# Decoder layer, middle norm: the diagonals of the inverse roots move from ScalarE to GpSimd

## What was changed

The function `diagonal` moves from ScalarE's program to GpSimd's, as a multiplication of the identity by the column of inverse roots. Only the middle norm has both halves, so only it is touched. On GpSimd it stands ahead of the addition of tile `i`, for tile `i - 3`; the last three diagonals follow the last addition. The three weight sums of the MLP's first product, which stood behind the additions of steps 5, 6 and 7, now follow one each behind the diagonals 6, 7 and 8. The first weight transform stays behind the addition of step 4. `QT` is 8 and `NT` is 9.

```diff
--- before.py
+++ after.py
@@ -511,14 +511,6 @@
         if use == 0:
             nc.scalar.activation(st[:, 1, NT - 1:NT], M.one[:, 0:1], ACT.Sqrt, scale=1.0)
 
-        def diagonal(i):
-            n = toks(i)
-            act.wait_ge(invb, i + 1)
-            if i >= 2:
-                act.wait_ge(bkd, b0 + i - 1)
-            nc.scalar.activation(diag[0:n, i % 2, 0:n], M.ident[0:n, 0:n], ACT.Copy, scale=st[0:n, 3, i:i + 1])\
-              .then_inc(dgr, 1)
-
         def square_back(i):
             n = toks(i)
             if front is None:
@@ -532,8 +524,6 @@
                                  scale=1.0 / D).then_inc(rtb, 1)
 
         for i in range(NT + PLAG):
-            if front is not None and back is not None and i >= PLAG:
-                diagonal(i - PLAG)
             if front is not None and (0 if use == 2 else norm.early) <= i < NT:
                 norm.square(act, i)
             if back is not None and LAG <= i < NT + LAG:
@@ -544,13 +534,27 @@
     if front is not None:
         @block.gpsimd
         def _(pool):
+            def diagonal(i):
+                n = toks(i)
+                pool.wait_ge(invb, i + 1)
+                if i >= 2:
+                    pool.wait_ge(bkd, b0 + i - 1)
+                pool.tensor_scalar(diag[0:n, i % 2, 0:n], M.ident[0:n, 0:n], st[0:n, 3, i:i + 1], None, ALU.mult)\
+                    .then_inc(dgr, 1)
+
             for i in norm.by_pool:
                 t = norm.order[i]
+                if back is not None and i >= PLAG:
+                    diagonal(i - PLAG)
                 norm.wait_read(pool, i)
                 wait_x(pool, M, t, 1 + use)
                 pool.tensor_tensor(x_tile(M, t), x_tile(M, t), norm.tmp_of(i), ALU.add).then_inc(norm.added, 1)
                 if feed is not None:
                     feed.begin_pool(pool, i)
+            if back is not None:
+                for i in range(NT - PLAG, NT):
+                    diagonal(i)
+                    feed.end_pool(pool, i)
 
     @block.vector
     def _(dve):
@@ -2817,8 +2821,10 @@
     def begin_pool(self, pool, i):
         if i == 4:
             self.transform_weights(pool, 0, "IT A11", 0)
-        if i in (5, 6, 7):
-            self.weight_sum(pool, 0, 0, i - 5)
+
+    def end_pool(self, pool, i):
+
+        self.weight_sum(pool, 0, 0, i - (QT + 1 - 3))
 
 
     def transform_weights(self, pool, g, what, p, second=False):
```

## The computation

```python
def rms_norm(x, w):
    xf = x.astype(jnp.float32)
    y = xf * lax.rsqrt(jnp.mean(xf * xf, axis=-1, keepdims=True) + EPS)
    return (y * w.astype(jnp.float32)).astype(x.dtype)

def finish(x, y_gla, y_nsa, w_out, norm_mix_post, norm_ffn_pre, norm_ffn_post, w_ff_up, w_ff_down):
    y = jnp.concatenate([y_gla, y_nsa], axis=-1) @ w_out
    x = x + rms_norm(y, norm_mix_post)          # front half of the middle norm
    h = rms_norm(x, norm_ffn_pre)               # back half of the middle norm
    u = jnp.square(jax.nn.relu(h @ w_ff_up))
    return x + rms_norm(u @ w_ff_down, norm_ffn_post)
```

## The kernel as it stood

| | us |
|---|---|
| measured, median of 3 (lowest to highest) | 1840.18 (1836.72 to 1841.26) |
| profiled execution, its own time | 1834.97 |
| its span | 1833.1 |
| PE busy | 1735.2 (95%) |
| VectorE busy | 1090.4 (59%) |
| GpSimd busy | 822.2 (45%) |
| ScalarE busy | 575.1 (31%) |

### Profiler output for the unedited kernel

The page is one execution under the profiler, slowest core; times in us unless marked ns, Lnnn a source line. Parts: engine busy times, 40 slices in busy tenths (PEclk is TensorE's granted clock), DMA queues, the critical chain, the costliest instruction groups (busy, mean ns, idle before and its releaser), DMA issues.

```text
span 1833.1 us, 26097 instructions
## 1 busy us (share of the span) xinstructions
PE 1735.2 (95%) x9958; PEld 1403.3 (77%) x9958; DVE 1090.4 (59%) x2064; ACT 575.1 (31%) x1202; POOL 822.2 (45%) x636
## 2 busy tenths in 40 slices
PE   8999999878999979999999988999999999999997
PEld 6888888764555557777767877888888888888886
DVE  5232110546766555565543038888689768977897
ACT  3311211347887744454541042220111011000202
POOL 3221221324454432222111239794677667666853
PEclk9999999989999989999998998999999999999999
DMA  5011222033000077666554142102011201220105
GB/s 148 24 47 52 72 50 70 24 113 107 7 7 10 10 288 284 218 248 247 206 178 152 40 150 92 46 24 92 24 46 47 70 23 47 70 69 2 46 1 185
DMA packets 89349, 166.52 MB, mean 91 GB/s; under 512 B 21617, under 2 KB 55065, under 8 KB 80969
## 3 DMA queue, kind: packets, MB, share of 16 engines
q1 hardware_dynamic: 78968, 97.73, 16.6%
q0 software_dynamic: 9216, 67.11, 10.1%
q10 hardware_dynamic: 1040, 0.00, 0.0%
HBM read 148.35 MB, written 20.66 MB: 92 GB/s over the span
## 4 chain that ended last, share of the span: by engine, by line
PE 62%; DVE 9%; issue 4%; POOL 2%; ACT 1%; DMA 1%; DVEq 0%; POOLq 0%; ACTq 0%
PE PS L2899 31%; PE PS L2015 8%; PE PS L312 5%; PE PS L1819 4%; PE PS L1804 4%; PE PS L1832 4%; DVE Z L2959 2%; DVE Z L2919 1%; PE PS L2025 1%; DVE srow L2919 1%; PE PS L2148 1%; PE PS L2033 1%; POOL Z L1663 1%; POOL X L551 1%; PE PS L2185 1%
## 5 line engine op out<-in xcount | busy, mean ns | idle before, releaser
L2959 DVE TENSOR_TENSOR Z<-PS,Z 128x516 f32<-128x516 f32 x432 | 289.6, 687 | 129.8 <-PE PS L2899 129.4
L2899 PE MATMUL PS<-srow,misc 128*128 128x258 f32 x560 | 135.3, 385 | 5.6 <-DVE Z L2959 5.6
L2899 PE MATMUL PS<-Z,X 128*128 128x258 f32 x584 | 136.9, 381 | 1.6 <-DVE Z L2959 1.6
L2015 PE MATMUL PS<-Z 128*128 128x256 f32 x512 | 129.5, 390 | 0.0
L1542 POOL DMA_INDIRECT Z<-in_cache_nsa_kv,idx x48 | 49.3, 1026 | 169.0 <-ACT X L2219 99.8
L2899 PEld LDWEIGHTS PS<-Z,X 128*128 128x128 f32 x584 | 110.8, 190 | 18.1 <-DVE Z L2959 2.0
L2899 PEld LDWEIGHTS PS<-srow,misc 128*128 128x128 f32 x560 | 107.2, 192 | 21.9 <-DVE Z L2959 6.0
L1125 DVE TENSOR_TENSOR Z<-PS,Z 128x516 f32<-128x516 f32 x27 | 18.8, 696 | 166.7 <-PE PS L312 166.7
L2899 PE MATMUL PS<-srow,X 128*128 128x258 f32 x480 | 113.3, 380 | 0.0
L2015 PEld LDWEIGHTS PS<-Z 128*128 128x128 f32 x512 | 92.1, 192 | 20.9 <-issue 10.8
L2913 ACT ACTIVATE Z<-Z 128x2064 f32<-128x2064 f32 x16 | 30.8, 1924 | 243.9 <-DVE Z L2959 243.9
(11 more groups left out here) (464 smaller groups left out, 4079.0 us busy)
## 6 DMA issues: line engine op xcount, KB each, us to landing
X<-in_w_ff_down SPq DMA_DIRECT2D x12, 1024.0 KB, 5.4
ring<-in_w_in SPq DMA_DIRECT2D x9, 1024.0 KB, 5.3
X<-in_x_prompt SPq DMA_DIRECT2D x8, 1024.0 KB, 8.5
ring<-in_w_ff_up SPq DMA_DIRECT2D x8, 1024.0 KB, 5.4
Z<-in_w_ff_up SPq DMA_DIRECT2D x8, 1024.0 KB, 5.4
out_y_prompt<-X SPq DMA_DIRECT2D x16, 512.0 KB
Z<-in_w_ff_down SPq DMA_DIRECT2D x4, 1024.0 KB, 5.0
X<-out_y_prompt SPq DMA_DIRECT2D x4, 1024.0 KB, 5.7
```

The source lines that it names most:

```text
L2015: last = nc.tensor.matmul(product(kind, v), w, x, start=(j == 0), stop=(j == 7))
L2899: last = nc.tensor.matmul(M.PS[:, N_.bank(n, e) + c, 0:HB], x[:, k, c * P:(c + 1) * P], y[:, k, :], start=e in (M1, M2, M5) and k == 0, st ...
L2959: nc.vector.tensor_tensor(N_.part(out, e), N_.view(n, e), N_.part(old, e), ALU.add).then_inc(N_.dve, 1)
```

## Measured

Run time went up by 0.69%.

| | before | changed |
|---|---|---|
| median us (lowest to highest), 6 runs each | 1837.85 (1831.80 to 1841.26) | 1850.81 (1845.83 to 1853.26) |
| ratio, 95% interval | | 1.0069 (1.0050 to 1.0088) |
| profiled execution, its own time | 1834.97 | 1848.74 |
| its span | 1833.1 | 1847.0 |

The account below looks back on a forecast made before the run. The middle norm's ring over four engines was taken to bound where the change acts, with PE nearly never idle afterwards; 7.7 us of lateness plus 0.6 for misses and clock gave 8.3 us, hence 1848.5 us, range 1844.5 to 1852.5.

Parts of the forecast that it names:

- forecast of "slower": Sign of the whole kernel's change: slower given chance 0.83, same 0.13, faster 0.04.
- The first turn back: Middle norm, PE: waits behind GpSimd's three residual additions and a 0.6 us diagonal, starts near 1088.6, 3.0 us late.
- The third: Third turn back: waits behind scale, addition, first weight transform and its diagonal, near 1098.9 for 1093.03, 5.9 us late.
- the fifth: Fifth turn back: repeats the third's wait without the transform, near 1107.9 for 1100.26, 7.7 us late.
- The ring: Middle norm over four engines: PE turns back only with the diagonal, front's next tile only behind that; lateness reaches 7.7 us.
- The clock term: 0.6 us added for misses and for a PE clock that more idle time may lower.
- The time of 1848.5 us: Predicted time of the changed kernel, with 8.3 us as the summed loss; range 1844.5 to 1852.5.
- everything behind the fifth turn back keeps its lateness: From the fifth turn back VectorE and PE set the pace as before, so everything behind keeps 7.7 us.
- The displaced weight sums: GpSimd behind the last addition: last sum done near 1123.5, S2 ends near 1148.7, PE needs it at 1149.3.
- The other side: PE's order hides the late diagonals and ScalarE's two on the chain, 0.8 us, are won: 1839.4 us; faster 0.04.

## Review

### Why the forecast of "slower" held, and why it was too small

The main cause of the 13.0 us: three turns back of PE (of the first, third and fifth tile) wait for a diagonal that GpSimd forms only behind a residual addition of 2.35 us it could have stood ahead of, the third also behind the first weight transform of 1.26 us. The waits themselves are some 7.6 us of it, and the low TensorE clock behind them some 5.4: with PE's waits filled by matmuls that nothing reads, the kernel took 1845.4 us. With the diagonals left on GpSimd but each placed one addition earlier, the kernel took 1839.6 us against 1837.8 before and 1850.8 changed. So it is the place in GpSimd's order, not the engine, its 0.60 us for a diagonal, or the moved sums.

Point by point:

- **The first turn back was forecast 3.0 us late**, behind three additions. It is 9.17 us behind the norm's first inverse root for 6.18 before: 2.99.
- **The third was forecast 5.9 and the fifth 7.7 us late** (by its own places, 1107.9 - 1100.26, the latter is 7.6), each through a ring of addition, diagonal, turn back, turn, square, root, scale and the next addition. With PE kept busy, so that the granted clock of the norm is 1.00, they are 5.78 and 7.55 us late (19.41 - 13.63, 28.41 - 20.86). The ring was sized right at full clock. In the changed kernel itself they are 8.32 and 11.42 us late.
- **The clock term failed.** The forecast had put 0.6 us for a lower PE clock and misses together. The new waits of 5.21, 4.62 and 3.17 us are each followed by turns back of 3.79, 3.39 and 3.78 us instead of about 2.0, at granted clocks of 0.50, 0.56 and 0.50: the lower of the two levels (1.2 instead of 2.4 GHz) for all or most of each. And the turns behind the first and fifth take 1.9 instead of 1.04. All of this lies in the ring, so the next scale, addition and diagonal come later by as much. Filling the waits with matmuls that nothing reads removed it: 6.4 us in the traces, 5.4 by the medians (1850.8 to 1845.4). That is the term that was sized too small, and the step where 8.3 us became 13.0. The Trainium skill, TensorE: Matmul & The Clock Gate, in "What's actually happening", lists two states of TensorE's clock, 1.2 GHz when idle or cold and 2.4 GHz when busy. The trace agrees, with 1.91 us at a granted clock of 0.50 for a turn that took 1.04 at full clock.
- **The time of 1848.5 us came nearer than the difference did, by luck.** It was 8.3 us on top of 1840.2, the median of three executions of the kernel before; over six that median is 1837.85. So 1848.5 is only 2.3 us below the measured 1850.8, and the difference is short by 4.7. The range of 1844.5 to 1852.5 us, taken from 1840.2, is 4.3 to 12.3 us of loss, and 13.0 lies beyond it.
- **That everything behind the fifth turn back keeps its lateness** holds at full clock: from it to the first MLP product PE took 7.17 us with its waits filled and 7.13 before. In the changed kernel it took 9.73.
- **The displaced weight sums were forecast just in time, 0.6 us ahead.** S2, the sum that GpSimd forms behind them for a later product of the MLP, ended 0.76 us ahead of PE's need. The sums moved alone, with the diagonals on ScalarE, cost nothing (ratio 0.9993, 0.9979 to 1.0007), and putting them back beside GpSimd's diagonals won nothing that the time resolves (1849.8 us). They are no part of the loss.
- **The other side, that PE's order hides the late diagonals and 0.8 us is won**, is refuted by the waits named above, which the profile puts down to GpSimd, and by the 13.0 us.

Left open: how much clock the kernel before itself loses in the norm from one execution to the next. One profile has 1.00 and 27.99 us there; the kernel that differs only in its late sums has 0.89 and 30.38 us, at the same median. So the shares of ring (about 7.5 us) and clock (5.4 to 6.4 us) are good to a microsecond or two. The 1.3 us that the changed kernel's profile shows more behind the norm (700.25 for 698.92) are absent with PE kept busy (698.87), with the same order on GpSimd, and their cause stays open.

### What to carry to other kernels

When a small operation moves to another engine, compare when its input is ready with what stands ahead of it in that engine's program order: here a 2.35 us addition ahead of a 0.6 us diagonal, and once a 1.26 us transform behind it, cost some 7.5 us in waits, as the delay lies in a ring that closes every second tile. Where TensorE stands in that ring, price its new waits twice: once for the time, and once for the next matmuls at half clock, by the rows that the kernel already has at either level (a product of the MLP at 3.57 us in the kernel before, at 2.01 in the changed one). Moved one addition earlier, GpSimd's diagonals cost nothing that the time resolves (1839.6 us for 1837.8, ratio 1.0005, 0.9992 to 1.0018), but they win nothing either: in the kernel before PE waited for only the first two of ScalarE's nine diagonals, 0.40 us each.

### What the runs showed of the hardware

Behind waits of like length the clock did not behave each time alike: a turn back behind 2.22 us of waiting took 2.05 us in the kernel before and 2.47 in the one with the sums late, and one behind 2.90 us took 3.11 with the diagonals one addition earlier. The fifth turn back, behind a wait of 0.95 us in both kernels, took 2.02 in the kernel before and 3.35 with the sums late. So such waits in this norm are a risk for the clock, not a fixed price.

GpSimd's diagonals vary with what VectorE does. The timeline of the changed kernel, behind its last addition:

```profile
1120.59 1.76 DVE L2931 TENSOR_TENSOR hT<-hT 128x516 f32<-128x516 f32 x1
...
1121.78 1.04 POOL L542 TENSOR_SCALAR srow<-ident,srow 128x128 f32<-128x128 f32 x1
...
1124.24 0.68 DVE L2925 TENSOR_TENSOR srow<-srow,hT 128x516 f32<-128x516 f32 x1
1124.25 1.15 POOL L542 TENSOR_SCALAR srow<-ident,srow 128x128 f32<-128x128 f32 x1
...
1126.10 1.09 DVE L2931 TENSOR_TENSOR hT<-hT 128x516 f32<-128x516 f32 x1
...
1126.62 1.04 POOL L542 TENSOR_SCALAR srow<-ident,srow 128x128 f32<-128x128 f32 x1
```

The 128x128 diagonals take 1.04 to 1.15 us here and 0.60 elsewhere, each beside a VectorE operation with two inputs in SBUF. The Trainium skill, SBUF — State Buffer, in "Who interferes with whom", says that a VectorE operation with two SBUF inputs contends with a GpSimd operation that reads SBUF, and that the port pair they share is an exclusive lock. The trace agrees: VectorE's operations end at 1122.35, 1124.92 and 1127.19, and the diagonals 0.47 to 0.48 us behind each. Only the first of the three is waited for, by PE's seventh turn back, which stands idle for 0.25 us.
